# A two-layer decoder trunk on eight cores: first loads reordered, two tiles mixed before projection, drains spread over steps

## What was changed

- The first loads are issued in another order: tile 0, its tables, the pool scale row, tile 1, the other tables, the small tables, the four maps, tile 2. The gain of the norm is loaded to all 128 partitions by its transfer; before, one row was loaded, spread by four matmuls and copied by ScalarE.
- TensorE mixes tiles 0 and 1 and then projects both by halves of the groups. Before, the second half of tile 0's groups and all of tile 1 came after tile 1's mix. Tile 0's split is made in halves too. The products of ones are 16 at the start instead of 13, 4 and 3.
- In the step after the classic ones of the up projection, three operations of ScalarE and VectorE change places.
- In the down projection VectorE runs one drain operation in each step after a product's end, instead of all four or eight at once. The x tiles 4 to 7 are loaded when 3, 18, 24 and 30 steps are done, counted from the end of the third product, instead of 3, 6, 9 and 12.
- The last result is stored in parts of 512, 256 and 256 columns, the middle one from ScalarE's queue, instead of two of 512.

```diff
--- before.py
+++ after.py
@@ -83,6 +83,7 @@
         SLICE_OF[_step] = RET0 + len(SLICE_OF)
 UP1 = RET0 + len(SLICE_OF)
 LAST_BLOCKS = 2
+LAST_PARTS = ((0, 4), (4, 6), (6, 8))
 EARLY_UP, HALVED_UP = 4, 2
 DOWN1 = UP1 + UP
 SLICES = DOWN1 + FT
@@ -430,6 +431,9 @@
 
         ps = ctx.enter_context(nc.psum_tensor("ps", [P, 8, HALF], F32))
 
+        def last_part(n):
+            return slice(P * LAST_PARTS[n][0], P * LAST_PARTS[n][1])
+
         def pair(b):
             return ps[:, b:b + 2, :].rearrange("p b n -> p (b n)")
 
@@ -464,7 +468,7 @@
         edge_in, edge_root, edge_scaled, edge_mixed, edge_done = sems(
             "edge_in edge_root edge_scaled edge_mixed edge_done")
         small_in, gain_pre_in, rows_cleared = sems("small_in gain_pre_in rows_cleared")
-        gain_in, eps_done, gain_kept, cols_in, rows_spread = sems("gain_in eps_done gain_kept cols_in rows_spread")
+        gain_in, eps_done, cols_in, rows_spread = sems("gain_in eps_done cols_in rows_spread")
         x0_root, mix_scaled, pool_done, d_hi_done, d_split = sems("x0_root mix_scaled pool_done d_hi_done d_split")
         pw_scaled, pw_hi_done, pw_split = sems("pw_scaled pw_hi_done pw_split")
         rows_in = sems("rows_in0 rows_in1")
@@ -514,11 +518,11 @@
         def mix_bank(t):
             return 4 if t == 1 else 0
 
-        SPLIT_IN_HALVES = 1
+        HALVED_TILES = 2
 
         def split_parts(t):
 
-            return t + 1 + (t >= SPLIT_IN_HALVES)
+            return t + 1 + min(t + 1, HALVED_TILES)
 
         def tokens_of(n):
 
@@ -723,17 +727,15 @@
 
             load_tile(0)
             sp.dma_start(mix_m[:, 0:G * P], pool_tables[:, 0:G * P]).then_inc(table_in[0], 16)
-            sp.dma_start(small[:, :], small_tables).then_inc(small_in, 16)
-            sp.wait_ge(rows_cleared, 2)
+            sp.wait_ge(rows_cleared, 1)
             sp.dma_start(pool_scale_b[0:1, :], first_row(pool_scale)).then_inc(rows_in[0], 16)
-            load_map(0)
-            load_map(1)
-            sp.dma_start(gain_post[0:1, :], first_row(norm_gain[0, 1])).then_inc(rows_in[1], 16)
             load_tile(1)
             sp.dma_start(mix_m[:, G * P:], pool_tables[:, G * P:]).then_inc(table_in[1], 16)
-            load_map(2)
-            load_map(3)
+            sp.dma_start(small[:, :], small_tables).then_inc(small_in, 16)
+            for g in range(G):
+                load_map(g)
             load_tile(2)
+            sp.dma_start(gain_post[:, :], first_row(norm_gain[0, 1]).broadcast_to([P, d])).then_inc(rows_in[1], 16)
             edge_rows = x.rearrange("(t s) c -> s t c", s=P)[P - WMAX:, EDGE_FIRST - 1:TT - 1, :]
             sp.dma_start(x_edge[0:EDGE_ROWS, :], edge_rows).then_inc(edge_in, 16)
             sp.dma_start(edge_m[0:EDGE_ROWS, :], edge_tables).then_inc(edge_in, 16)
@@ -789,10 +791,10 @@
             for s in range(SLICES):
                 load(s)
 
-            for n in range(2):
+            for n in (0, 2):
                 sp.wait_ge(out_ready, n + 1)
-                sp.dma_start(out[:, n * HALF:(n + 1) * HALF], y_tok[:, n * HALF:(n + 1) * HALF]).then_inc(out_done, 16)
-            sp.wait_ge(out_done, 32)
+                sp.dma_start(out[:, last_part(n)], y_tok[:, last_part(n)]).then_inc(out_done, 16)
+            sp.wait_ge(out_done, 48)
 
         @block.gpsimd
         def _(pool):
@@ -809,7 +811,6 @@
                 tt(x_sb, x_sb, y_sb, ALU.add).then_inc(x1_done, 1)
 
 
-            pool.memset(gain_post[:, :], 0.0).then_inc(rows_cleared, 1)
             for g in range(G):
                 ks = slice(g * GC, (g + 1) * GC)
                 pool.wait_ge(pw_hi_done, g + 1)
@@ -953,7 +954,7 @@
                 pool.dma_start(h_scr[t], src).then_inc(h_stored[t // TH], 16)
 
             for t in range(TH, TT):
-                pool.wait_ge(slice_done, DOWN0 + 3 * KD + 3 * (t - TH + 1))
+                pool.wait_ge(slice_done, DOWN0 + 3 * KD + (3, 18, 24, 30)[t - TH])
                 pool.dma_start(x_st1[:, t - TH, :], x_scr[t]).then_inc(x_in[t], 16)
             for t in range(TH):
                 add(t, TT + t, x_st0[:, t, :], y_st0[:, t, :])
@@ -1079,7 +1080,7 @@
                 last.then_inc(tr_done, 1)
 
 
-            FIRST_IDLE, SECOND_IDLE, THIRD_IDLE, X2_IDLE = 13, 4, 3, 18
+            FIRST_IDLE, X2_IDLE = 16, 18
 
             def mix_edges():
 
@@ -1119,7 +1120,7 @@
                 last.then_inc(pool_done, 1)
 
             def pool_project(t, groups=range(G)):
-                if t != SPLIT_IN_HALVES:
+                if t >= HALVED_TILES:
                     pe.wait_ge(d_split, split_parts(t))
                 if t >= 2:
                     pe.wait_ge(yn_done, t - 1)
@@ -1127,7 +1128,7 @@
                 for g in groups:
                     if t == 0:
                         pe.wait_ge(pw_split, g + 1)
-                    if t == SPLIT_IN_HALVES and g % (G // 2) == 0:
+                    if t < HALVED_TILES and g % (G // 2) == 0:
                         pe.wait_ge(d_split, split_parts(t - 1) + 1 + g // (G // 2))
                     for c in range(GC):
                         k = g * GC + c
@@ -1149,18 +1150,13 @@
 
             pe.wait_ge(eps_done, 1)
             keep_busy(FIRST_IDLE, 5)
+            pool_mix(0)
             pe.wait_ge(rows_in[0], 16)
             spread(pool_scale_b, SCALE_BANK)
-            keep_busy(SECOND_IDLE, 5)
-            pool_mix(0)
-            pe.wait_ge(rows_in[1], 16)
-            spread(gain_post, 4)
-            keep_busy(THIRD_IDLE, 3)
-            pool_project(0, range(G // 2))
-            pe.wait_ge(gain_kept, 1)
             pool_mix(1)
-            pool_project(0, range(G // 2, G))
-            pool_project(1)
+            for half in range(2):
+                for t in range(HALVED_TILES):
+                    pool_project(t, range(G // 2 * half, G // 2 * (half + 1)))
             pool_mix(2)
             mix_edges()
             for m in range(2, TT + 3):
@@ -1576,7 +1572,7 @@
 
             def pool_high(t):
                 act.wait_ge(pool_done, t + 1)
-                if t == SPLIT_IN_HALVES:
+                if t < HALVED_TILES:
                     for ks in (slice(0, KH), slice(KH, KT)):
                         run(a_cols(a_hi, t)[:, ks, :], pair(mix_bank(t)).rearrange("p (k n) -> p k n", k=KT)[:, ks, :],
                             ACT.Copy).then_inc(d_hi_done, 1)
@@ -1599,15 +1595,13 @@
                 root(u, pair(2 + 4 * (u % 2)), 0, y_root)
 
             first_root(0)
+            first_root(1)
+            pool_high(0)
             map_high(0)
-            pool_high(0)
             map_high(1)
-            act.wait_ge(rows_spread, 2)
-            run(gain_post[:, :], pair(4), ACT.Copy).then_inc(gain_kept, 1)
-            first_root(1)
+            pool_high(1)
             map_high(2)
             map_high(3)
-            pool_high(1)
             first_root(2)
             act.wait_ge(edge_in, 32)
             pool_root(x_edge[0:EDGE_ROWS, :], stat[0:EDGE_ROWS, 1, 6:8], edge_root)
@@ -1677,19 +1671,25 @@
             for n in (T2, T3, T1, T4):
                 high_tokens(n, LAST_TILE)
 
+            def keep_base(i):
+                wait_product(act, i, MADE1)
+                wait_quad(act, i - 2, GOT_12)
+                run(base_t[:, i % 2, :], ps[:, quad_bank(i, 0), :], ACT.Copy).then_inc(base_kept, 1)
+
             for i in range(CLASSIC, FT):
                 act.wait_ge(slice_done, 2 * i)
                 act.wait_ge(w_summed, 2 * (i - CLASSIC) + 2)
                 run(sum_hi[:, SUM4, :], sum4_f[:, :], ACT.Copy).then_inc(sub_hi_done, 1)
+                if i == CLASSIC + 1:
+                    keep_base(i)
                 if i > CLASSIC:
                     wait_quad(act, i - 1, GOT_12)
                     wait_kept(act, i - 1, 2)
                     act.wait_ge(g_stored[(i - 1) % 2], (EVEN_STORES, ODD_STORES)[(i - 1) % 2] * ((i - 1) // 2))
                     tap_of(i - 1, 0, u_t[:, 0, :])
 
-                wait_product(act, i, MADE1)
-                wait_quad(act, i - 2, GOT_12)
-                run(base_t[:, i % 2, :], ps[:, quad_bank(i, 0), :], ACT.Copy).then_inc(base_kept, 1)
+                if i != CLASSIC + 1:
+                    keep_base(i)
 
                 wait_raw(act, 2 * i + 1)
                 wait_product(act, i - 1, MADE4)
@@ -1891,6 +1891,8 @@
                     accum_out=stat[:, 0, n:n + 1]).then_inc(last_squared, 1)
             act.wait_ge(last_summed, 1)
             run(stat[:, 0, 2:3], stat[:, 0, 2:3], ACT.Sqrt, scale=1.0 / d, bias=stat[:, 0, 7:8]).then_inc(last_root, 1)
+            act.wait_ge(out_ready, 2)
+            act.dma_start(out[:, last_part(1)], y_tok[:, last_part(1)]).then_inc(out_done, 16)
 
         @block.vector
         def _(dve):
@@ -2023,12 +2025,12 @@
                 ins.then_inc(pw_scaled, 1)
 
             scale_table(0)
+            scale_table(1)
             dve.wait_ge(small_in, 16)
             dve.wait_ge(rows_spread, 1)
             scale_map(0)
```

(75 more changed lines are left out.)

## The computation

```python
def pool_mixer(h, w_groups, scale):      # windows 2, 4, 8, 16, one for each 256 channels
    ...
    parts.append((c - c_shift) / count - hf[..., lo:hi])
    ...
    y = einsum('bsgc,gcd->bsgd', diff, w_groups)
    return y * scale

def conv_glu(h, w_up, conv_w, conv_b, w_down):
    u = h @ w_up                         # 1024 -> 2 x 2816
    ...                                  # causal depthwise convolution, width 3
    return (silu(gate) * val) @ w_down

def reference(x, ...):
    for layer in range(2):
        h = rms_norm(x, gains[0])
        m = pool_mixer(...) if layer == 0 else retention(...)
        x = x + rms_norm(m, gains[1])
        h = rms_norm(x, gains[2])
        x = x + rms_norm(conv_glu(h, ...), gains[3])
    return x
```

## The kernel as it stood

| | |
|---|---|
| measured, median of 3 | 1095.86 us (1095.25 to 1096.11) |
| the profiled execution | 1096.82 us |
| its span, slowest core (core 5) | 1095.0 us |
| spans of cores 0 to 7 | 1088.1, 1094.6, 1093.3, 1091.3, 1089.1, 1095.0, 1090.4, 1087.3 us |
| granted clock of cores 0 to 7 | 0.999, 0.994, 0.996, 0.997, 0.999, 0.998, 0.996, 1.000 |
| busy on core 5 | TensorE 1078.7, VectorE 768.4, ScalarE 476.1, GpSimd 310.9 us |

### Its profile

The page is one execution under the profiler, slowest core; times in us unless marked ns, Lnnn a source line. Parts: engine busy times, 40 slices in busy tenths (PEclk is TensorE's granted clock), DMA queues, the critical chain, the costliest instruction groups (busy, mean ns, idle before and its releaser), DMA issues.

```text
span 1095.0 us, 15796 instructions; the slowest of 8 cores (1087.3 to 1095.0 us)
## 1 busy us (share of the span) xinstructions
PE 1078.7 (99%) x6260; PEld 947.5 (87%) x6260; DVE 768.4 (70%) x985; ACT 476.1 (43%) x720; POOL 310.9 (28%) x331
## 2 busy tenths in 40 slices
PE   8999999999999999999999999999999999999997
PEld 7998888888888888888788778899889999999996
DVE  3899999988988889877966668983454402434466
ACT  5864444434344444434543347661216212124365
POOL 2569326645366346110010003110004100301220
PEclk9999999999999999999999999999999999999999
DMA  8531466465655646448858866853338526998992
GB/s 231 180 116 39 110 140 141 135 136 148 140 144 126 150 119 164 111 108 234 224 190 244 248 197 187 252 210 103 99 108 289 193 77 195 337 326 281 293 292 85
DMA packets 68878, 194.46 MB, mean 178 GB/s; under 512 B 8098, under 2 KB 9458, under 8 KB 68804
## 3 DMA queue, kind: packets, MB, share of 16 engines
q1 hardware_dynamic: 50244, 138.35, 41.3%
q0 software_dynamic: 18560, 55.09, 19.7%
HBM read 157.76 MB, written 40.89 MB: 181 GB/s over the span
## 4 chain that ended last, share of the span: by engine, by line
PE 81%; DVE 11%; DMA 4%; ACT 2%; issue 1%; SPq 0%; DVEq 0%; ACTq 0%
PE ps L1040 20%; PE ps L1042 20%; PE ps L1041 20%; PE ps L1338 16%; DMA w_raw<-in_weights 2%; DVE ring_lo L1956 2%; DMA w_corner<-in_weights 2%; DVE conv L2085 1%; PE ps L1380 1%; PE ps L1103 1%; PE ps L1078 1%; DVE w_lo L1906 1%; DVE t_lo L2106 1%; DVE y_stp L1972 1%; DMA pool_scale_b<-in_pool_scale 0%
## 5 line engine op out<-in xcount | busy, mean ns | idle before, releaser
L1040 PE MATMUL ps<-a_hi,w_hi 128*128 128x512 f32 (+1 forms) x416 | 149.6, 360 | 0.1
L1042 PE MATMUL ps<-a_hi,w_lo 128*128 128x512 f32 (+1 forms) x416 | 148.4, 357 | 0.0
L1041 PE MATMUL ps<-a_lo,w_hi 128*128 128x512 f32 (+1 forms) x416 | 148.4, 357 | 0.0
L1040 PE MATMUL ps<-ring_hi 128*128 128x512 f32 x308 | 121.6, 395 | 3.6 <-DVE ring_lo L1956 2.7
L1041 PE MATMUL ps<-ring_lo,ring_hi 128*128 128x512 f32 x308 | 120.6, 392 | 0.0
L1042 PE MATMUL ps<-ring_hi,ring_lo 128*128 128x512 f32 x308 | 120.6, 392 | 0.0
L2085 DVE SCALAR_TENSOR_TENSOR conv<-u_t,cols,conv 128x1023 f32<-128x1023 f32 x80 | 104.6, 1308 | 19.1 <-ACT conv L1640 17.5
L1041 PE MATMUL ps<-t_lo,sum_hi 128*128 128x512 f32 x240 | 93.4, 389 | 0.0
L1040 PE MATMUL ps<-t_hi,sum_hi 128*128 128x512 f32 x240 | 93.4, 389 | 0.0
L1042 PE MATMUL ps<-t_hi,sum_lo 128*128 128x512 f32 x240 | 93.4, 389 | 0.0
L1040 PEld LDWEIGHTS ps<-a_hi,w_hi 128*128 128x128 f32 x416 | 78.6, 189 | 11.6 <-issue 0.3
(11 more groups left out here) (330 smaller groups left out, 2558.7 us busy)
## 6 DMA issues: line engine op xcount, KB each, us to landing
w_raw<-in_weights SPq DMA_DIRECT2D x94, 512.0 KB, 5.0
raw_more<-in_weights SPq DMA_DIRECT2D x48, 512.0 KB, 8.4
w_own<-in_weights SPq DMA_DIRECT2D x32, 512.0 KB, 5.6
sum_scratch<-conv POOLq DMA_DIRECT2D x62, 256.0 KB, 4.0
w_raw<-in_weights SPq DMA_DIRECT2D x44, 256.0 KB, 4.9
w_raw<-sum_scratch SPq DMA_DIRECT2D x42, 256.0 KB, 4.0
w_raw<-g_scratch SPq DMA_DIRECT2D x32, 256.0 KB, 4.0
g_scratch<-conv POOLq DMA_DIRECT2D x11, 512.0 KB, 5.2
```

Source lines behind the costliest of these rows:

```text
L1040: mm(dst, lhs[0], rhs[0], start=start, stop=False, skip_group_check=more)
L1041: mm(dst, lhs[0], rhs[1], start=False, stop=False, skip_group_check=more)
L1042: return mm(dst, lhs[1], rhs[0], start=False, stop=stop, skip_group_check=more)
```

## A guess before measuring

TensorE was taken as the bound, 1078.7 of 1095.0 us busy. Core 5 losing 4.3 us and each core 2 to 3 us at the start gave a slowest span about 1090, plus about 1: 1091.0 us, 80% range 1087.0 to 1094.6.

## On the chip

Slower: a run takes 0.64% more time than it did.

The kernel after takes 1100.69 us (median of 7; 1100.41 us in its fastest execution) against 1095.86 us before: ratio 1.0064, 95% interval [1.0035, 1.0092]. It is slower, and outside the predicted range. In some executions of every kernel a whole die ran at a visibly lower clock; the ratios and what is said of single executions leave those out, the medians do not unless it is said, and of one experiment, the late loads alone, only one execution is then left. Of the six executions of the kernel after that are left, four took 1100.4 to 1100.7 us and two took 1105.88 and 1107.01 us.

A forecast was written before the change was run, and what follows sets the result against it.

The forecast's parts named there:

- The later x loads ease the weights' queue: Down projection: loading x tiles later was to relieve the queue that brings weights; no separate size was given.
- Spread drains cure core 5's stall: Down stage, core 5: one drain a step was to remove 2.5 us of waiting and 1.8 us below full clock, 4.3 us.
- The start: First 60 us: reordered loads and mixes were to cut waits and filler products, net 2 to 3 us on each core.
- The clock: Core 1, first 60 us: 5.1 us lost to reduced clock; the new order was to help, some loss remaining.
- The strongest way to the other side: Long gap before the first projections throttles more cores early, another 3 to 5 us each, ending at 1097 us; slower 0.06.
- The measured time, about 1 us above the slowest span: Whole kernel: the slowest core's span of about 1090 us was to be measured about 1 us higher.
- The last stores in three parts: End of the kernel: storing the last result in three parts was to be worth some tenths of a us.

## Review

### Why the prediction was wrong

The main cause of the measured outcome is one line. Three of the four x tile loads in the down projection were moved to later steps on GpSimd, the last one to where 63 of 77 steps are done. GpSimd's first residual addition stands behind that load in its program, ScalarE's next operand half stands behind the addition, and VectorE's behind ScalarE's; with four places in the ring of steps, TensorE ran dry for 4.3 us on all eight cores and then ran at half its rate for about 5 us. The stage from step 33 of the down projection to the start of layer 1 grew from 123.3 to 132.0 us. With the loads back at their old steps and everything else of the change kept, it took 124.3 us and the kernel 1093.46 us. With the late loads alone put into the kernel before, it took 131.4 us and the kernel 1101.11 us (one execution). With the last load three steps earlier, it took 124.9 us and the kernel 1093.64 us. The kernel before took 1094.41 us beside these three. The time itself rose by only 4.8 us because in the profile of before the slowest core stood 4.1 us above the median core (1095.0 against 1090.9 us), and in most executions after only about 1 us above it.

Step by step:

- **"The later x loads ease the weights' queue" is the step that failed.** I counted the move of three loads to later steps as a help, priced it by the traffic they would leave or meet, and did not ask what stands behind them on the engine that issues them. GpSimd's own adds, its first at 659.42 us on core 3, were in the trace of before. There the old loads of steps 3 and 12 were issued at 597.89 and 622.37 us, 2.72 us a step, which puts a load at step 30 at about 671 us, behind the time of that addition. The sum had no term for this. The term is +7.7 us on each core (132.0 against 124.3 us with the loads back), larger than every gain in the sum.
- **Spread drains cure core 5's stall, worth 4.3 us: not shown, and a price left out.** Before, TensorE of core 5 waited 2.5 us behind eight drains, and the stage took 127.8 us there against 123.1 to 124.3 on the others, so the size of the stall was right. With the drains spread and the loads early, all cores took 124.3 us and none had the stall. But with the drains in one block and the loads late none had it either, and seven of eight cores took at most 1.2 us more than the fastest before; so whether the spread drains remove it, the later loads do, or it simply did not come back in one profile, stays open. What is shown is the price: 1.0 us on each core, because the first transposes now wait for the last drains. I had no term for it.
- **The start, 2 to 3 us on each core from the new order of the first loads and mixes: missed.** Tile 2's mix (the products with the pooling table that precede its projection) began 3.1 us earlier on core 3 (21.83 for 24.96 us), as the sum had it. Then TensorE waited 3.07 us, since the gain, now 512 KB, stood ahead of the edge tables in the queue. The start of the up projection, a median over the cores, moved from 91.2 to 91.6 us. I had named the 512 KB as a cost, but looked for it at the maps and projections, where the waits stayed at 0.3 us on that core. With the gain's load moved behind the tables, the up projection began at 89.1 us, 2.1 us sooner than before the change.
- **The clock: the wrong direction.** I hoped the denser start would give some of core 1's clock back. Instead all eight cores had a granted clock of 0.66 to 0.82 from 30 to 40 us, where before four cores kept 1.00 and the four others had 0.66 to 0.83; on core 3 the gap of 3 us ends at 30.38 us, where this stretch begins. The strongest way to the other side that I gave, more cores throttled early for 1097 us, had this part right, but not the loss that counted.
- **The measured time, about 1 us above the slowest span: 1.8 to 1.9 us.** It was 1096.82 against 1095.0 us in the profile of before, and 1105.88 against 1104.0 us after. The sum was 0.8 us short here.
- **The last stores in three parts, some tenths: no gain.** From VectorE's last row operation to the end of the span, core 3 took 3.9 us before (1087.36 to 1091.3) and 4.5 us after (1093.68 to 1098.2), core 1 took 4.0 us in both.
- **What I did not price:** TensorE's two waits for VectorE in the up projection, 1.2 us together on core 3 before, are gone after, and the stage from the start of the up projection to step 33 of the down projection is 1.3 us shorter (median of the cores). The reordered step of the up projection is the likely cause; it was not tried alone.

### What to carry to other kernels

When an issue of a transfer is delayed, look at what follows it in the program of the engine that issues it, and at when that work was needed; the transfer's traffic is the smaller question. A wait on a late step of a ring-buffered stage is dangerous when work behind it feeds the ring: the slack is the ring's depth (here four steps), and three steps of delay were the difference between 0.3 and 4.3 us. A load that grows from a row to all partitions is better issued behind the transfers on which an engine in the chain waits next: here that moved the start of the up projection from 91.1 to 89.1 us.

### What the runs showed that I had not expected

- A wait of 4.3 us costs about 7 us: on core 3 the matmuls came every 0.43 us instead of 0.23 us after it, from 675.3 to 680.2 us, which is another 2.5 us, and with the last load three steps earlier the stage was 7.1 us shorter. The clock over the 30 us around the wait was 0.89. The Trainium skill gives in "TensorE: Matmul & The Clock Gate", section "Part 1: The HAM clock gate (the 'warmup' mystery)", two rates of the array, 1.2 and 2.4 GHz; the two spacings agree, as one is nearly twice the other.
- A transfer of 512 KB put ahead of a small one of 100 KB, on the same queue, moved the small one's landing by about 2 us (a median over the cores of 12.4 us after its issue, against 10.5 us when the large one stood behind).
- The variants without the load at step 30 were faster than the median of the kernel before, 1094.41 us, in 15 of 25 executions, but 8 of the 25 had a core above 1095 us, and none of the three ratios is clear of 1. In the two of the eight that were profiled, the slowest core waited 4.2 and 8.4 us in the up projection. One profile can miss a stall that comes in every third execution.
